# Layer 1 attention of a two-layer trunk: a weight cast placed between the two query blocks' exponentials, probabilities and their transposes one piece earlier, mask by three products

## The edit

The head n=0 to n=1 step of ScalarE's exponentials gets a weight cast between the two query blocks (that of the next piece), and the next piece's own cast is left out where it stood. On VectorE both scalings come one piece earlier, on TensorE the transposes, on ScalarE their copies out of PSUM. The mask is added by three products of 512 columns, where eight stood (four of 128 and four of 256 columns); for this the band matrix, with its second half repeated twice ahead of it, lies in a part of `act` that is free at that time.

```diff
--- before.py
+++ after.py
@@ -287,8 +287,8 @@
             qcol = lp[:].rearrange("p a b -> p (a b)")
             rq, neg_rq, rq_log, neg_sinks = qcol[:, 0:8], qcol[:, 8:16], qcol[:, 16:24], qcol[:, 32:32 + SWA_HEADS]
             q_cos, q_rotm = ang[:, 0, :], ang[:, 1, 0:P]
-            band_r = wbah[:].rearrange("p k c -> p (k c)")
-            ident_r = wbal[:].rearrange("p k c -> p (k c)")[:, 0:P]
+            band_r = act_[:, 14].rearrange("p a c -> p (a c)")
+            ident_r = act_[:, 15, 0, 0:P]
             s5 = ExitStack()
             with s5:
                 ost = sb("out_stage", [P, 2, TT, 256], scope=s5)
@@ -716,8 +716,9 @@
                 return exps, copy
 
             def common(layer):
-                def mixout(t):
-                    split(MIXOUT[layer] + t + AHEAD)
+                def mixout(t, cast=True):
+                    if cast:
+                        split(MIXOUT[layer] + t + AHEAD)
                     g, q = mix_order(layer, t)
                     if q == 3:
                         residual(S_PHASE[f"mix{layer}"], MIXOUT[layer], g, 4)
@@ -725,7 +726,7 @@
                 first = 0
                 if layer == 1:
                     for t in range(32, SWA_LAST):
-                        mixout(t - 32)
+                        mixout(t - 32, t != 34)
                         swa_side(t)
                     first = 9
                 for t in range(first, 32):
@@ -817,8 +818,8 @@
 
             def swa_side(t):
 
-                g = (t - 9) // 4
-                if t >= 9 and g < 8 and t == 4 * g + 9:
+                g = (t - 8) // 4
+                if t >= 8 and g < 8 and t == 4 * g + 8:
                     act.wait_ge(pt_done, g + 1)
                     if g:
                         act.wait_ge(pv_done, g)
@@ -837,6 +838,8 @@
                             f(sc[:, i, 0:P] if n == 0 else sc[:, i, P:384], src, ACT.Exp, scale=rq[:, k:k + 1],
                               bias=sst[:, 1, k:k + 1], accum_out=sst[:, 2, k:k + 1])
                         f(sst[:, 4, 4 * n:4 * n + 4], sst[:, 3, 4 * n:4 * n + 4], ACT.Exp).then_inc(s_exp, 1)
+                        if n == 0:
+                            split(SWQ + t + 1 + AHEAD)
                 g = (t - 3) // 4
                 if g < 8 and t == 4 * g + 3:
                     swa_rope(N_ROPE + 2 + g, GROUP[SWQ] + g, 3)
@@ -877,7 +880,8 @@
                     act.wait_ge(svT, 1)
                     nc.scalar.copy(vtok[:, :, 0:2, :], B[0][:].rearrange("p (t k c) -> p t k c", t=TT, k=2)).then_inc(sv_ready, 1)
             for t in range(32):
-                split(SWQ + t + AHEAD)
+                if t < 5 or t % 4 != 2:
+                    split(SWQ + t + AHEAD)
                 if t == 0:
                     act.wait_ge(svT, 2)
                     nc.scalar.copy(vtok[:, :, 2:4, :], B[0][:].rearrange("p (t k c) -> p t k c", t=TT, k=2)).then_inc(sv_ready, 1)
@@ -1398,13 +1402,13 @@
 
             def swa_first(t):
 
-                g = (t - 8) // 4
-                if t >= 8 and g < 8 and t == 4 * g + 8:
-                    softmax_out(g, 1)
-
-            def swa_side(t):
                 g = (t - 7) // 4
                 if t >= 7 and g < 8 and t == 4 * g + 7:
+                    softmax_out(g, 1)
+
+            def swa_side(t):
+                g = (t - 6) // 4
+                if t >= 6 and g < 8 and t == 4 * g + 6:
                     softmax_out(g, 0)
                 g = (t - 3) // 4
                 if g < 8 and t == 4 * g + 3:
@@ -1474,7 +1478,9 @@
                     v.tensor_scalar(q_cos, cosb[:], gain, SWA_HD ** -0.5, ALU.mult, ALU.mult)
                     v.tensor_scalar(q_rotm, c_("rot"), gain, SWA_HD ** -0.5, ALU.mult, ALU.mult)
                     v.tensor_copy(ident_r, ident)
-                    v.tensor_copy(band_r, c_("band", 256))
+                    for k in range(2):
+                        v.tensor_copy(band_r[:, k * P:k * P + P], c_("band", 256)[:, P:256])
+                    v.tensor_copy(band_r[:, TOK:512], c_("band", 256))
                     v.tensor_scalar(neg_sinks, sinks[:], -1.0, None, ALU.mult).then_inc(q_tables, 1)
                     dve.wait_ge(q_tables, 1)
                 if t in (11, 15):
@@ -1492,6 +1498,9 @@
         @block.tensor
         def _(pe):
             mm = nc.tensor.matmul
+
+            def two(ap):
+                return ap.rearrange("p (k c) -> p k c", k=2)
 
             def transpose(o, i):
                 return nc.tensor.transpose(o, i, ident)
@@ -1939,8 +1948,8 @@
                             o = 4 * n + 2 * m
                             last = mm(B[0][:, o:o + 2], nsq[:, m * TOK + n * P:m * TOK + n * P + P], halves, start=True, stop=True)
                     last.then_inc(n_ss, 1)
-                g = (t - 8) // 4
-                if t >= 8 and g < 8 and t == 4 * g + 8:
+                g = (t - 7) // 4
+                if t >= 7 and g < 8 and t == 4 * g + 7:
                     pe.wait_ge(s_prob, 2 * g + 2)
                     for i in range(4):
                         for b in range(3):
@@ -1954,9 +1963,10 @@
                         pe.wait_ge(pt_copied, g)
                     else:
                         pe.wait_ge(ksw_ready, 2)
-                    for i, n in ((0, 0), (2, 0), (0, 1), (1, 0), (3, 0), (1, 1), (2, 1), (3, 1)):
-                        mm(score_cols(i, n), ident_r, band_r if n else band_r[:, P:TOK],
-                           start=(i, n) in ((0, 0), (1, 0), (2, 1)), stop=False, skip_group_check=True)
+                    mm(B[2][:], ident_r, band_r, start=True, stop=False, skip_group_check=True)
+                    mm(B[3][:], ident_r, band_r, start=True, stop=False, skip_group_check=True)
+                    mm(two(B[4][:]), ident_r, band_r[:, TOK:512].unsqueeze(1).to_broadcast([P, 2, TOK]), start=True, stop=False,
+                       skip_group_check=True)
                     for i, n in ((2, 1), (1, 0), (0, 0), (3, 0), (2, 0), (1, 1), (0, 1), (3, 1)):
                         half, q0 = i % 2, i // 2 * TOK + n * P
                         rows = slice(64 * half, 64 * half + 64)
```

More of the change, by code:

```diff
@@ L1399, in swa_first @@
             def swa_first(t):
-                g = (t - 8) // 4
-                if t >= 8 and g < 8 and t == 4 * g + 8:
+                g = (t - 7) // 4
+                if t >= 7 and g < 8 and t == 4 * g + 7:
                     softmax_out(g, 1)
             def swa_side(t):
-                g = (t - 7) // 4
-                if t >= 7 and g < 8 and t == 4 * g + 7:
+                g = (t - 6) // 4
+                if t >= 6 and g < 8 and t == 4 * g + 6:
                     softmax_out(g, 0)
```

## The computation

```python
q, k, v = split_cols(qkv, SWA_SIZES)
q = apply_rope(rmsnorm(q.reshape(bsz, s, SWA_HEADS, SWA_HD), q_norm), cos, sin)
k = apply_rope(rmsnorm(k.reshape(bsz, s, SWA_KV_HEADS, SWA_HD), k_norm), cos, sin)
...
sc = jnp.einsum('bnqkgd,bnjkd->bnkgqj', qb, kb).astype(jnp.float32) * (SWA_HD ** -0.5)
...
valid = (rel >= 0) & (rel < SWA_WINDOW) & (bidx * blk + kj - blk >= 0)
sc = jnp.where(valid[None, :, None, None], sc, -jnp.inf)
...
m = jnp.maximum(jnp.max(sc, axis=-1, keepdims=True), sink)
p = jnp.exp(sc - m)
denom = jnp.sum(p, axis=-1, keepdims=True) + jnp.exp(sink - m)
o = jnp.einsum('bnkgqj,bnjkd->bnqkgd', p / denom, vb.astype(jnp.float32))
```

## The kernel as it stood

| | |
|---|---|
| time, median of 3 runs | 2749.2 us (2742.68 to 2750.34) |
| profiled execution: time, span | 2747.97 us, 2746.2 us |
| TensorE busy, share of the span | 2634.7 us, 96% |
| VectorE busy | 1763.8 us, 64% |
| ScalarE busy | 1133.2 us, 41% |
| chain that ended last, by engine | PE 83%, DVE 9%, ACT 4% |
| mean granted TensorE clock | 0.985 of full speed |

### Its profile

One profiled execution on the slowest core, in us unless ns is written; L12 is line 12 of the kernel. 1 busy time (PEld: TensorE's weight loads), 2 busy tenths in 40 slices (PEclk: granted clock), 3 DMA queues, 4 the chain that ended last, 5 costly groups with the idle time before them and its releaser, 6 DMA issues.

```text
span 2746.2 us, 46683 instructions
## 1 busy us (share of the span) xinstructions
PE 2634.7 (96%) x18488; PEld 2442.7 (89%) x18488; DVE 1763.8 (64%) x2497; ACT 1133.2 (41%) x1470; POOL 10.1 (0%) x18
## 2 busy tenths in 40 slices
PE   6898998999999999999999999999899999999999
PEld 5798898899898899889988998899788998899889
DVE  4666667665777764776477666665677647764774
ACT  2334444343444443444344344543344434443443
POOL 0000000000000000000000000000000000000000
PEclk8999999999999999999999999999899999999999
DMA  5343433355445556555555553345255665665554
GB/s 153 100 118 106 116 109 110 120 158 173 146 148 187 186 184 184 184 186 187 182 186 184 158 161 100 93 135 165 85 184 183 191 183 178 185 192 183 181 188 151
DMA packets 429635, 432.64 MB, mean 158 GB/s; under 512 B 15487, under 2 KB 427796, under 8 KB 429108
## 3 DMA queue, kind: packets, MB, share of 16 engines
q1 hardware_dynamic: 422832, 422.63, 50.0%
q0 software_dynamic: 1584, 5.40, 0.7%
q10 hardware_dynamic: 5076, 2.56, 0.3%
HBM read 428.44 MB, written 2.10 MB: 157 GB/s over the span
## 4 chain that ended last, share of the span: by engine, by line
PE 83%; DVE 9%; ACT 4%; issue 2%; DMA 1%; SPq 0%; POOL 0%; ACTq 0%; DVEq 0%
PE stream L1528 24%; PE stream L1513 13%; PE stream L1514 12%; PE stream L1515 12%; PE stream L1529 12%; DVE w_lo L900 2%; PE bank L1607 1%; PE bank L1548 1%; ACT w_hi L492 1%; ACT scores L837 1%; PE bank L1497 1%; PE stream L1607 1%; DMA cst<-in_consts 1%; DMA stage<-in_mem 1%; DVE k_buf L954 0%
## 5 line engine op out<-in xcount | busy, mean ns | idle before, releaser
L900 DVE TENSOR_TENSOR w_lo<-w_raw,w_hi 128x1024 fp32r<-128x1024 f32 x800 | 965.5, 1223 | 605.3 <-ACT w_hi L492 601.5
L492 ACT CAST w_hi<-w_raw 128x1024 fp32r<-128x1024 f32 x800 | 834.8, 1048 | 835.3 <-PE stream L1515 481.1
L1528 PE MATMUL stream<-h,w_hi 128*128 128x512 f32 x2816 | 995.6, 399 | 0.0
L1529 PE MATMUL stream<-h,w_lo 128*128 128x256 f32 x2816 | 790.9, 281 | 0.0
L1528 PEld LDWEIGHTS stream<-h,w_hi 128*128 128x128 f32 x2816 | 529.1, 188 | 131.9
L1513 PE MATMUL stream<-act,w_hi 128*128 128x256 f32 x2016 | 578.5, 287 | 1.0 <-DVE act L927 1.0
L1515 PE MATMUL stream<-act,w_lo 128*128 128x256 f32 x2016 | 571.5, 283 | 0.0
L1514 PE MATMUL stream<-act,w_hi 128*128 128x256 f32 x2016 | 571.4, 283 | 0.0
L1529 PEld LDWEIGHTS stream<-h,w_lo 128*128 128x128 f32 x2816 | 532.0, 189 | 0.1
L1513 PE MATMUL stream<-h,w_hi 128*128 128x256 f32 x1536 | 460.3, 300 | 2.9 <-DVE w_lo L900 2.9
L1514 PE MATMUL stream<-h,w_hi 128*128 128x256 f32 x1536 | 439.6, 286 | 0.0
(11 more groups left out here) (353 smaller groups left out, 1739.5 us busy)
## 6 DMA issues: line engine op xcount, KB each, us to landing
w_raw<-in_ffn_in_w SPq DMA_DIRECT2D x352, 512.0 KB, 4.5
w_raw<-in_ffn_out_w SPq DMA_DIRECT2D x176, 512.0 KB, 4.4
w_raw<-in_hyb_in_w SPq DMA_DIRECT2D x96, 512.0 KB, 3.8
w_raw<-in_swa_in_w SPq DMA_DIRECT2D x48, 512.0 KB, 3.6
w_raw<-in_xkv_w SPq DMA_DIRECT2D x32, 512.0 KB, 3.5
w_raw<-in_hyb_out_w SPq DMA_DIRECT2D x32, 512.0 KB, 3.5
w_raw<-in_swa_out_w SPq DMA_DIRECT2D x32, 512.0 KB, 3.5
w_raw<-in_xq_w SPq DMA_DIRECT2D x16, 512.0 KB, 3.5
```

Of the source, the lines that this page charges most:

```text
L492: nc.scalar.copy(whi[:, k], raw[:, n % NRAW]).then_inc(hi_split, 1)
L900: v.tensor_tensor(wlo[:, k], raw[:, n % NRAW], whi[:, k].bitcast(F32), ALU.subtract).then_inc(lo_split, 1)
L1528: mm(bank[:, m, :], whi[:, k, kk, w], h[:, kt, :, :], start=(q == 0 and kk == 0), stop=False, skip_group_check=True)
L1529: last = mm(bank[:, m, 0:TOK], wlo[:, k, kk, w], h[:, kt, 0, :], start=False, stop=(q == 3 and kk == len(kts) - 1), skip_group_check=True)
```

## Expected

TensorE was taken to bound the kernel, busy but for two recurring waits. Waits were to save 6.3 us, with the mask 9 us, giving 2740.5 us, range 2733 to 2748.

## Timing with the edit

About level: a run takes 0.43% less time than it did.

| | before | changed |
|---|---|---|
| time, median (14 runs each) | 2746.25 us (2741.46 to 2750.34) | 2735.02 us (2726.83 to 2741.64) |
| ratio, 95% interval | | 0.9957 (0.9948 to 0.9966) |
| profiled execution: time, span | 2747.97 us, 2746.2 us | 2732.31 us, 2730.5 us |
| TensorE busy | 2634.7 us, 96% | 2625.6 us, 96% |
| VectorE, ScalarE busy | 1763.8, 1133.2 us | 1765.6, 1131.3 us |

The change made the kernel faster by 0.43%, 11.8 us by the ratio (2746.25 x 0.0043), 9.3 to 14.3 us by its interval.

What follows compares the result with a forecast made beforehand.

Steps and rivals of the forecast that it cites:

- 6.3 us less waiting: TensorE in the eight head groups: waits for probabilities and evacuated queries fall from 13.5 to about 7 us.
- 2.8 us for the mask: TensorE's mask: eight products of about 1.1 us become three of some 0.77 us, saving 0.35 us a group.
- The wait ahead of the transposes: TensorE: probabilities come 8.8 us after the scores, transposes are reached after 7.85; about 0.9 us a group, 7 us in all.
- The rotary product's wait: TensorE's 5.1 us wait for evacuated queries goes away: VectorE evacuates earlier, a piece and the transposes stand ahead.
- 13.5 us is all that reordering can give back: TensorE's two recurring waits, 8.4 us before transposes and 5.1 before the rotary product, cap the gain, about 1.7 us a group.
- The way to slower: Transposes lose about 4.9 us of cover, probabilities gain only some 2; wait nearly 4 us a group, about 2763 us; slower: chance 0.07.

## Afterwards

### Why the prediction was right on the direction, how far its size was luck, and which of its terms were off

The prediction was 2740.5 us with a range of 2733 to 2748; measured were 2735.0 us, inside it. It said that TensorE would stop once a group rather than twice, and that the mask would cost less, and both came out. The size came close in part by luck. Forecast were 6.3 us less waiting and 2.8 us for the mask; measured were 3.6 and 1.8 us, 5.4 us of a gain of 11.8 us. The rest came from two things that the forecast put at nothing: what a stop costs beyond its wait, and the clock. Its start was off as well: the 2740.5 us were counted from 2749.2 us, the median of three runs, where fourteen gave 2746.25 us.

In what follows, a head group is the attention of four query heads, "mask to mask" is the time from the first mask product of a group to that of the next, and the stage is the stretch from the first rotary product of the queries to cross-attention, 291.2 us before and 281.5 us after the change. At full clock a group took 20.97 us before and 20.17 us after, 0.80 us less.

**The main cause of the gain is VectorE's order.** Its two scalings of the probabilities now come ahead of a weight subtraction and of the query evacuation (its copy of the queries out of PSUM). With cast and mask changed but the scalings late, a head group took 20.56 us from mask to mask and the kernel 2739.8 us; with the scalings early and all else equal it took 19.05 us and the kernel 2726.9 us. That is 1.51 us a group, more than any other part.

**The earlier transposes gave most of that back.** With them early as well, which is the change, a group takes 20.17 us and the kernel 2735.0 us: 1.12 us a group lost. TensorE reaches the transposes before the probabilities are there and stops 1.00 us. One piece later it finds them, and the queries too (by 0.05 us), and does not stop at all. The prediction reckoned with that wait of 0.9 us a group, but took it as part of the price; it did not ask what the scalings alone would give. So a group's 0.80 us are 0.19 for the cast, 0.22 for the mask and 1.51 for the scalings, less 1.12 for the transposes.

**The cast between the exponentials is needed with early transposes, and is little in itself.** Alone, with the mask, it took 20.97 to 20.56 us, 0.19 of it its own, by a shorter wait for the queries (0.26 us in place of 0.46). With the cast behind the exponentials and all else as changed, the weight subtraction that stands ahead of the scalings waits 4.05 us for it, TensorE stops 3.13 us in place of 1.00, and the kernel takes 2766.0 us. VectorE takes its instructions strictly in order, and the trace shows it: it idles 4.05 us although the first block's exponentials, which the scaling behind the subtraction needs, end 3.2 us before that subtraction starts. The Trainium skill says the same (PSUM — Partial Sum Buffer, Engine vs sequencer instructions): "ScalarE/VectorE/GpSimdE queues are strict FIFO." Whether the cast is needed with late transposes too was not run. An estimate from the two traces says yes: with the cast behind, the evacuated queries are there 15.1 us after the first mask product, and with late transposes TensorE wants them at 13.05 us, a stop of some 2 us a group, which would make it no faster than before.

**The wait ahead of the transposes: right for a normal group, short for the first.** The prediction had the probabilities 8.8 us behind the scores and 7.85 us of TensorE's work in that time, a wait of 0.9 us; measured were 1.00 us in seven groups. It took eight times this, 7 us. The first group has no product with v of an earlier group ahead of its transposes, 1.7 us less work to cover the wait, and waited 2.91 us. All in all 9.9 us.

**The rotary product's wait went away, as forecast:** 0.46 us a group before, none after. A weight piece and the transposes stand between the evacuation's input and the product, and the evacuation, which starts at 1701.80 us and takes 0.68 us, is long over when the product starts at 1705.05 us.

**The mask was mis-sized: 0.22 us a group, not 0.35.** The eight products took 1.01 us up to the first score product, not 1.1; the three took 0.79, not 0.77. The 1.1 came from a misread row. The prediction took the row of six as six products of 128 columns, 0.84 us in all; but over the eight groups this line holds 32 of 128 and 16 of 256 columns, so four and two a group:

```profile
L1958 PE MATMUL bank<-ba_hi,ba_lo x48: 221/277/332, 1647.6 to 1798.6; 128*128 128x128 f32 x32, 128*128 128x256 f32 x16
```

And the 0.84 us reach to the end of the last one, while the next product starts already 0.68 us after the first. In all the mask gave 1.8 us, not 2.8.

**"13.5 us is all that reordering can give back" was wrong.** With the scalings early and the transposes late the stage took 274.0 us, 17.2 less than before, of which the mask is 1.8; the other 15.4 us are more than the 13.5. In the changed kernel the waits fell from 13.5 to 9.9 us, by 3.6, and the mask gave 1.8; that is 5.4, but the stage became 9.7 us shorter. A stop costs more than the idle time in its row. Against the kernel with cast and mask only, the changed kernel has 0.21 us less idle time a group (0.26 and 0.95 against 1.00), and is 0.39 us faster; against the kernel without any stop it has 1.00 us more, and is 1.12 us slower. So a stop carries another 0.12 to 0.18 us, about 1 us in six groups that lost one. The rows give a reason: in a stream, weight products start 0.12 us apart, but each row is 0.28 us long, and the wait is counted from the end of the last row. The 0.16 us between are lost with each stop and stand in no wait:

```profile
1699.41 0.28 PE L1523 MATMUL stream<-h,w_hi 128*128 128x256 f32 x1
1699.53 0.28 PE L1524 MATMUL stream<-h,w_lo 128*128 128x256 f32 x1
```

The rest is the clock. In the trace before two groups ran partly at half clock, with 23.07 and 22.56 us from mask to mask, in the changed kernel's one, with 21.79 us. The first of them is 1.28 us shorter after the change although its idle time grew by 0.54 us and the mask gave only 0.22, which leaves 1.6 us to the clock; the other was 1.59 us above the 20.97 us of a group at full clock. Together that is 3.2 us. These are rows of before and then of the changed kernel, over such a stretch (window, length, PE busy, PEld busy, DVE, ACT, POOL, clock, DMA share, GB/s):

```profile
1664.00:1666.00 2.00, 2.00 (x11) 2.00 (x11) 1.97 (x4) 1.41 (x3) 0.00 (x0) 0.50 0.24 44
...
1751.00:1754.00 3.00, 3.00 (x16) 3.00 (x15) 2.86 (x8) 1.24 (x3) 0.00 (x0) 0.50 0.47 138
```

```profile
1659.00:1661.00 2.00, 2.00 (x10) 2.00 (x11) 1.51 (x2) 0.45 (x1) 0.00 (x0) 0.50 0.04 12
```

The sum 3.6 + 1.8 + 1.0 + 3.2 is 9.6 us, against the stage's gain of 9.7. The Trainium skill names the two levels of 1.2 and 2.4 GHz (TensorE: Matmul & The Clock Gate, What's actually happening); the rows agree, with 0.50 and 1.00. The first such stretch of each kernel follows a long stop (2.37 us before, 2.91 after), but before a stop of 2.72 us, ahead of the last transposes, was followed by full clock, and the stretch at 1751 us follows a stop of only 0.95 us, of which five others had no such effect. Why the clock fell there, and whether it does in every run, stays open: the 3.2 us rest on one trace of each kernel.

The stage's 9.7 us lie within the interval of the measured gain, 9.3 to 14.3 us. But the clock differs over all runs too. Its mean over the whole kernel was 0.9865 in the fourteen runs of the changed kernel and 0.9832 in eighteen runs of the kernel before. Among these eighteen, the seven at 0.982 have a median of 2749.2 us and the four at 0.985 and 0.986 one of 2744.7 us. So a part of the 11.8 us goes with the clock, and how much of that the change brings about is not shown. What late transposes gain does not hang on it: with them the mean clock was 0.9845, below the changed kernel's, and the time the shortest.

**The way to slower did not come about.** It was a wait of nearly 4 us a group, if VectorE delivered only some 2 us earlier. It delivered 5.2 us earlier, and TensorE reached the transposes 5.25 us earlier, so the wait stayed at about 1 us. The danger is real, though: with the cast put back behind the exponentials the wait was 3.13 us and the kernel 19 us slower than before.

### What to carry to other kernels

When a wait is to go away by moving both the producer and the consumer earlier, try the producer alone first: here the producer's move was worth 1.51 us a group and the consumer's cost 1.12. Engines that work in order make a short step wait for a long one ahead of it, so what stands between the input and the needed result on each engine is to be read off before anything is moved. A bound of the gain from idle time alone can be too low: here a stop also cost 0.12 to 0.18 us outside its wait, and some stops were followed by half clock. A grouped row names one shape and may hold several; count the shapes before a price per instruction is taken from it.

### What the runs showed of the hardware

- Each of the eight stops of TensorE, 3.13 to 5.04 us long, in the kernel with the cast behind the exponentials was followed by transposes at half clock (1.97 us for eight in place of 1.09; granted clock 0.57 over 1709 to 1713 us). Stops of 1.00 us were followed by full clock in all seven groups of the changed kernel, and a stop of 2.72 us in the kernel before was too. In all six kernels the first head group ran partly at half clock; its stop was 1.78 us long with the transposes late, 2.17 us with cast and mask only, 2.37 us before, 2.91 and 2.92 us in the changed kernel and with eight mask products, 5.04 us with the cast behind. The expected 16 us for the added waits of the kernel with the cast behind became 31 us against the changed kernel (2765.97 less 2735.02).
- A stop of TensorE cost 0.12 to 0.18 us beyond its idle time, where the profile's rows of 0.28 us at a distance of 0.12 us would give 0.16 us.
- The three mask products of 512 columns started 0.23 to 0.24 us apart, twice the 0.12 us of weight products of 256 columns. Before, four mask products of 128 and two of 256 columns took 0.68 us from start to start; at 0.12 us for one of 256 that is an estimated 0.11 us for one of 128, hardly less.
